# Identity products on TensorE in eleven of its pauses, in a one-core NSA and retention layer

## The chip, the core and the metric

The kernel runs on 1 core of a Trainium2 chip. The metric is the device time of one execution in microseconds (us), as the median of several runs. All times below are us unless marked ns. "PE" is TensorE, "PEld" its weight loads, "DVE" VectorE, "ACT" ScalarE, "POOL" GpSimd and "SP" SyncE. L374 is line 374 of the kernel.

## What is computed

One layer of a decoder for a prompt of 1024 tokens and 8 sample tokens, width 1024, all in float32:

```python
hp = rmsnorm(xp, ln1)                                   # 1024 + 8 rows of 1024
q, gt, rows, win, rq, rk, rv, rg = project(hp, w_in)    # 1024 x 3352
o_nsa = compressed + selected + window attention, gated # 8 heads, 2 key groups
o_r = retention in chunks of 128, normed, gated         # 8 heads
xp = xp + concat(o_nsa, o_r) @ w_out
xp = xp + swiglu(rmsnorm(xp, ln2), w_gate, w_up, w_down)   # 2816 wide
y = rmsnorm(xp, ln_f)
```

Each of the 8 samples also reads 2048 cached tokens (16 pages), compresses them in blocks of 32, and attends to the compressed, the selected and the window rows. For the prompt, with 1024 tokens, every block is among the selected ones, so that branch is a causal attention.

## The kernel before

The work goes through six stages in a row. Each is one block (`nc.Block()`), in which every engine has its own list of instructions; at the end of a block all engines wait for each other, and then start the next.

1. `stage_project(..., 0, 4)`: norms and transposes the input, and projects the four retention chunks of columns. Each product is made of three float32r matmuls of a high and a low half (`split_products`, L374). The retention itself is computed beside it, a step or two behind.
2. `stage_project(..., 4, NCH)`: the chunks "kv", "win" and "q" (7 chunks of 9 row tiles in all, `NI = 63`). The tensor program runs `n` from `n0` to `n1 + 2`: the product of tile `n`, the transposes (L738) of tile `n - 1` after its rotary step (`roped`).
3. `stage_sequences`: sequence 0 is the prompt, 1 to 8 the samples. A step of the tensor program runs `compress(q, 0)`, `values(q - 2)`, `scores(q - 1)`, `compress(q, 1)`. `compress` (wait for the POOL copy `b_grouped`) transposes token rows (L998) and multiplies them with the compression weights (L1017); `compressed(q)` (L1035, L1040) is the second product; `values(q)` waits for the scaled scores (`b_scaled`, DVE L1292), transposes them (L1049) and multiplies them with the values (L1058). After the last sequence `retention()` transposes the retention output (L975, L980). POOL's last work in this stage is `prepare_attention` (L818, L811), which makes the masks (`c_masks`) and the first padded queries of the next stage.
4. `stage_attention`: the prompt's three branches, 192 units, in an order written out beforehand (`EVENTS_C`): "S" is the scores of a unit (L1471, and a mask product L1474), "T" transposes its probabilities (L1488), "V" multiplies them with values (L1500). Scores run three units ahead: the list begins S 0, S 1, S 2, T 0, S 3. The "mix" turns (L1482) transpose the summed output of a row tile; the last one is alone at the end.
5. `stage_mix_out`: the product with `w_out` (L374), whose halves ACT (L379), DVE and POOL (L383) make at the start, then the second norm, its transposes (L1669), and the split of these.
6. `stage_feed_forward`: SwiGLU in three parts, again by L374, and the last norm. The first weights are split by ACT (L379) and POOL (L383) at its start.

The tensor program of the attention begins with these lines, and goes down the list:

```python
pe.wait_ge(s["c_masks"], 4)
for what, i in EVENTS_C:
    if what == "S":
```

PE works its list in order: what stands ahead of a wait is done before that wait is looked at. The kernel's other functions that the change touches follow.

Of the kernel before, what the change touches and what calls it, by code (L numbers as in the profile page):

```python
# [24 lines left out]
P = 128  # L25
# [3 lines left out]
NB_SEQ = 8  # L29
# [4 lines left out]
NT = 9  # L34
# [340 lines left out]
    return done  # L375


def round_to_hi(act, hi, x):
    return act.activation(hi, x, ACT.Copy)  # L379

# [8 lines left out]
def stage_project(nc, s, m, io, first, end):  # L389
# [19 lines left out]
    with nc.Block() as block:  # L409
# [279 lines left out]
        @block.tensor  # L689
        def _(pe):  # L690
            pe.wait_ge(s["ident_in"], 16)

            def turn_half(i, half):

                r = rows(i)
                pe.wait_ge(s["h_done"], i + 1)
                wait(pe, "hT_lo", 2 * i + half)
                for k in range(4 * half, 4 * half + 4):
                    done = pe.transpose(m.banks[:, 0, P * (k % 4):P * (k % 4) + r],
                                        m.xt[i % 2][0:r, k * P:(k + 1) * P], m.ident[0:r, 0:r])  # L700
                done.then_inc(s["turned"], 1)

            if first == 0:
                turn_half(0, 0)
                turn_half(0, 1)
            for n in steps:
                if n < n1:
                    kind, ch, t = CHUNKS[n // NT], n // NT, n % NT
                    r = rows(t)
                    if n < NT:  # L710
                        pe.wait_ge(s["hT_lo"], 2 * n + 2)
                    wait(pe, "raw_done", n - 1)
                    for k in range(KT):
                        if n + 1 < NT and k in TURN_STEPS:
                            wait(pe, "tkept", turns_before(n - 1))
                            turn_half(n + 1, TURN_STEPS.index(k))
                        if t == 0:
                            pe.wait_ge(s["aw_lo"], KT * ch + k + 1)
                        last_mm = split_products(pe, m.banks[0:r, 6 + n % 2, 0:WIDTH[ch]],
                                                 [x[:, k, t * P:t * P + r] for x in m.hT],  # L720
                                                 [w[:, 0:WIDTH[ch]] for w in m.wk[k]], k == 0, k == KT - 1)
                        if t == NT - 1 and ch + 1 < end and k < KT - 1:
                            last_mm.then_inc(s["w_used"], 1)
                    last_mm.then_inc(s["proj_done"], 1)
                k = n - 1
                if here(k) and turns(k):
                    kind, t = CHUNKS[k // NT], k % NT
                    r = rows(t)
                    pe.wait_ge(s["roped"], k + 1)
                    wait(pe, "tkept", turns_before(k))  # L730
                    if n + 1 < NT:
                        pe.wait_ge(s["hT_lo"], 2 * n + 4)
                    if kind == "q":
                        src, cols = m.qp[k % 2], [0, 128, 256, 384]
                    else:
                        src, cols = m.raw[k % NRAW], [256] if kind == "kv" else [0] if kind == "win" else [0, 128]
                    for i, at in enumerate(cols):
                        last = pe.transpose(m.banks[:, 0, P * i:P * i + r], src[0:r, at:at + P], m.ident[0:r, 0:r])  # L738
                    last.then_inc(s["tturned"], 1)
                k = n - 2  # L740
                if here(k) and is_ret(k):
                    j = ret_before(k)
                    pe.wait_ge(s["tkept"], turns_before(k) + 1)
                    wait(pe, "att_masked", j)
                    for h2 in range(2):
                        at = slice(64 * h2, 64 * h2 + 64)
                        last = pe.matmul(m.banks[:, 1 + h2, 0:P], m.rT[j % 2][at, 1, :], m.rT[j % 2][at, 0, :],
                                         start=True, stop=True)
                    last.then_inc(s["att_done"], 1)
                k = n - 3  # L750
                if here(k) and is_ret(k):
                    hp, t, j = CHUNKS[k // NT][1], k % NT, ret_before(k)
                    v = m.raw[k % NRAW][:, 256:384]
                    pe.wait_ge(s["att_masked"], j + 1)
                    pe.wait_ge(s["kd_done"], j + 1)
                    wait(pe, "state_done", j)
                    for h2 in range(2):
                        at = slice(64 * h2, 64 * h2 + 64)
                        o = m.banks[:, 3 + h2, 0:HD]
                        pe.matmul(o, m.att[j % 2][:, h2, :], v[:, at], start=True, stop=(t == 0))  # L760
                        if t > 0:
                            pe.matmul(o, m.qd[j % 2][at, :], m.state[hp][at, :], start=False, stop=True)
                    pe.matmul(m.banks[:, 5, 0:P], m.kd[j % 2], v, start=True, stop=True).then_inc(s["o_done"], 1)
# [65 lines left out]
def stage_sequences(nc, s, m, io):  # L829
# [19 lines left out]
    with nc.Block() as block:  # L849
# [102 lines left out]
        def _(pe):  # L952
# [32 lines left out]
            def compress(q, kv):  # L985
                nch = chunks_of(q)
                nb = nch - 1
                pe.wait_ge(s["b_grouped"], 2 * q + kv + 1)

                def turn_rows(i):  # L990
                    u = TURN_AT["kv"[kv], q, i]
                    free_turn_bank(pe, u)
                    for x in range(4):
                        g, half = divmod(x, 2)
                        if q or half == 0:
                            t = HCH * half + 2 * i
                            src = m.cmpg[:, kv, g, t:t + 2, :].rearrange("p t d -> p (t d)")
                            last = pe.transpose(m.banks[:, u % 2, P * x:P * x + P], src, m.ident)  # L998
                    last.then_inc(s["b_turned"], 1)

                turn_rows(0)
                turn_rows(1)
                if kv == 0 and q:
                    compressed(q - 1)
                done = 2 * q + kv
                if q == 0 and kv:
                    pe.wait_ge(s["b_w_in1"], 48)
                wait(pe, "b_gelu", 2 * done)
                for i in range(4):
                    if i in (1, 2):  # L1010
                        turn_rows(i + 1)
                    if done == 0 and i % 2 == 0:
                        pe.wait_ge(s["b_w_in0" if i else "b_w_first"], 96 if i else 64)
                    pe.wait_ge(s["b_kept_act"], kept_by(TURN_AT["kv"[kv], q, i] + 1, False))
                    for k in (i, 4 + i, 8 + i, 12 + i):
                        for mt in range(2):
                            last = pe.matmul(m.banks[:, 2 + mt, 0:2 * nb], m.w1[kv][:, k, P * mt:P * mt + P],  # L1017
                                             m.XT[:, k % 8, :, k // 8:k // 8 + nb], start=(k == 0), stop=(k == 15))
                    if i == 0 and kv == 1 and 1 <= q - 1:
                        if 1 <= q - 2:  # L1020
                            turn_output(q - 2)
                        importance(q - 1)
                last.then_inc(s["b_hidden"], 1)
                if q == 0:
                    position_bias(kv)
                    pe.wait_ge(s["b_bias_kept"], kv + 1)
# [16 lines left out]

            def values(q):

                pe.wait_ge(s["b_scaled"], q)
                wait(pe, "b_vc_kept", q + 2 if q + 1 <= NB_SEQ else q + 1)
                for i in range(21):
# [376 lines left out]
def stage_attention(nc, s, m, io):  # L1425
# [25 lines left out]
    with nc.Block() as block:  # L1451
# [6 lines left out]

        @block.tensor
        def _(pe):  # L1460
            pe.wait_ge(s["c_masks"], 4)
            for what, i in EVENTS_C:
                if what == "S":
                    t, hh, g, br = UNITS[i]
                    pe.wait_ge(s["c_queries"], 2 * t + 2)
# [10 lines left out]
                elif what == "T":  # L1476
                    wait(pe, "c_kept_dve", copied_before(i - 1, True))
                    wait(pe, "c_kept_act", copied_before(i - 1, False))
                    if TURNS_C[i][0] == "mix":
                        pe.wait_ge(s["c_osum"], TURNS_C[i][1] + 1)  # L1480
                        for x in range(4):
                            last = pe.transpose(m.banks[:, 5 + i % 2, P * x:P * x + P], m.osum[:, P * x:P * x + P], m.ident)  # L1482
# [134 lines left out]
def stage_mix_out(nc, s, m, io):  # L1617

    wait = s.wait
    with nc.Block() as block:  # L1620
# [26 lines left out]

        @block.tensor
        def _(pe):
            for i in range(NT + 1):  # L1650
                if i < NT:
                    r = rows(i)
# [10 lines left out]
                if i >= 1:  # L1663
                    j = i - 1
                    r = rows(j)
                    pe.wait_ge(s["d_h"], j + 1)
                    wait(pe, "h2_lo", j - 1)
                    for k in range(KT):
# [85 lines left out]
def stage_feed_forward(nc, s, m, io):  # L1754
# [19 lines left out]
    with nc.Block() as block:  # L1774
# [33 lines left out]
        @block.tensor  # L1808
        def _(pe):

            for phase, n, at, is_e, e_before in ph_pairs:
                nf = PARTS[phase // 2][1]
                with pe.Fori(0, n) as p:
# [227 lines left out]
```

## Time and profile before

| | |
|---|---|
| time, median of 3 runs | 2212.46 (2211.5 to 2213.88) |
| the profiled execution's own time | 2213.31 |
| its span, first to last instruction | 2211.6 |
| mean granted TensorE clock over the span | 0.974 of 2.4 GHz |
| busy: PE, PEld, DVE, ACT, POOL | 95%, 82%, 35%, 27%, 21% |
| 16 DMA engines, mean | 60 GB/s |

A page of the profile gives busy times, the chain of work that ended last and the costliest groups. The table of windows gives the busy time of each engine in a stretch and the clock that TensorE was granted there, as a share of 2.4 GHz: 1.00 is 2.4 GHz and 0.50 is 1.2 GHz. In a timeline a row is one run of like instructions: start, length, engine, line, operation, output and input, count, and in brackets the idle time ahead of it with what ended it. A row's length reaches to the modelled end of its last matmul.

### The profile page before, as it was taken

The page shows a single profiled execution, that of the slowest core. Times are in us where ns is not written, and L with a number is a line of the kernel's source. Part 1 is how long each engine was busy: PE and PEld are TensorE (multiplying, and loading weights), DVE is VectorE, ACT ScalarE, POOL GpSimd, SP SyncE. Part 2 cuts the span into 40 slices and gives each one's busy share as a digit, 9 for nine tenths or more (in the row PEclk, how much of TensorE's full clock was granted, in tenths as well). Part 3 has the DMA queues.
Part 4 walks back from the last instruction along what each step waited for, and adds up shares of the span by engine and source line. Part 5 has one row for each costly group of instructions (what it writes and reads, how often), then busy time and mean ns, then how long its engine had stood idle before and what let it go on. Part 6 is the DMA issues. An engine that isn't in the chain of part 4 may idle for free. (4 is left out here: it accounts for less than half of the span.)

```text
span 2211.6 us, 34591 instructions
## 1 busy us (share of the span) xinstructions
PE 2095.4 (95%) x12669; PEld 1812.5 (82%) x12669; DVE 772.1 (35%) x1454; ACT 599.4 (27%) x1269; POOL 459.7 (21%) x433
## 2 busy tenths in 40 slices
PE   6999989978999999699999989899999999999998
PEld 5777768856776777488888868699999999999987
DVE  5544433554344444455444453301111011111015
ACT  4310112112333333265444442222110111111112
POOL 0111112212223321210000002133321333223330
PEclk9999989988999999699999989999999999999999
DMA  5211102047886773020000002121111111111123
GB/s 176 68 58 39 39 26 84 30 103 123 112 108 103 100 100 52 24 68 1 1 1 1 1 29 106 66 75 43 45 48 47 48 47 43 43 51 44 45 69 116
DMA packets 159455, 131.89 MB, mean 60 GB/s; under 512 B 15257, under 2 KB 147050, under 8 KB 159010
## 3 DMA queue, kind: packets, MB, share of 16 engines
q1 hardware_dynamic: 155234, 121.85, 23.7%
q0 software_dynamic: 4096, 8.40, 2.2%
q8 instruction: 76, 1.25, 0.2%
q14 instruction: 49, 0.40, 0.1%
HBM read 117.85 MB, written 16.55 MB: 61 GB/s over the span
## 5 line engine op out<-in xcount | busy, mean ns | idle before, releaser
L374 PE MATMUL banks<-halves 128*128 128x344 f32 (+4 forms) x5184 | 855.8, 327 | 12.6 <-POOL halves L383 12.6
L374 PEld LDWEIGHTS banks<-halves 128*128 128x128 f32 (+1 forms) x5184 | 821.2, 188 | 43.1 <-issue 7.5
L383 POOL TENSOR_TENSOR halves<-core,halves 128x1024 fp32r<-128x1024 f32 (+1 forms) x143 | 243.8, 1712 | 641.4 <-ACT halves L379 491.4
L374 PE MATMUL banks<-hidden 128*128 128x512 f32 (+3 forms) x1512 | 349.7, 387 | 9.1 <-DVE hidden L383 9.1
L374 PEld LDWEIGHTS banks<-hidden 128*128 128x128 f32 (+1 forms) x1512 | 254.7, 179 | 77.6 <-issue 9.7
L1017 PE MATMUL banks<-arena 128*128 128x254 f32 (+1 forms) x1152 | 248.4, 372 | 11.2 <-ACT arena L1148 7.1
L1017 PEld LDWEIGHTS banks<-arena 128*128 128x128 f32 x1152 | 208.8, 194 | 37.4 <-issue 6.2
L379 ACT ACTIVATE halves<-core 128x1024 fp32r<-128x1024 f32 (+1 forms) x85 | 88.1, 1047 | 388.4 <-PE banks L374 369.6
L1929 DVE TENSOR_TENSOR core<-banks,core 128x344 f32<-128x344 f32 x66 | 34.0, 516 | 440.6 <-PE banks L374 440.6
L1500 PE MATMUL banks<-kept,arena 128*128 128x64 f32 (+1 forms) x1184 | 172.9, 277 | 6.4 <-ACT arena L1532 4.2
L1500 PEld LDWEIGHTS banks<-kept,arena 128*128 128x128 f32 (+1 forms) x1184 | 151.1, 191 | 20.6 <-issue 16.9
L1471 PE MATMUL banks<-kept,arena 128*128 128x128 f32 (+4 forms) x720 | 161.2, 342 | 0.9 <-PEq L849 0.9
L1517 ACT ACTIVATE arena<-banks,arena 128x63 f32<-128x63 f32 (+8 forms) x192 | 109.5, 571 | 166.9 <-DVE arena L1570 149.7
L1570 DVE TENSOR_REDUCE arena<-banks 128x1 f32<-128x640 f32 (+4 forms) x184 | 102.4, 558 | 128.1 <-PE banks L1474 126.4
L1471 PEld LDWEIGHTS banks<-kept,arena 128*128 128x128 f32 x720 | 116.6, 192 | 32.6 <-issue 16.2
L930 POOL DMA_DIRECT2D arena<-in_cache_kv x128 | 67.8, 530 | 235.4 <-PE banks L1058 209.7
L1488 PE MATMUL banks<-core,arena 128*128 128x128 f32 (+1 forms) x592 | 109.7, 280 | 0.2 <-ACT arena L1517 0.2
L561 POOL TENSOR_TENSOR retention<-core,retention 128x256 f32<-128x256 f32 (+1 forms) x36 | 30.3, 841 | 261.4 <-ACT core L544 261.4
L1576 DVE COPY arena<-banks 63x128 f32<-63x128 f32 (+4 forms) x129 | 59.5, 461 | 62.3 <-PE banks L1488 61.2
L1148 ACT ACTIVATE arena<-banks 128x512 f32<-128x512 f32 (+1 forms) x72 | 39.7, 577 | 147.5 <-PE banks L998 147.0
L629 DVE TENSOR_TENSOR retention<-core,retention 128x128 f32<-128x128 f32 (+1 forms) x72 | 37.6, 564 | 119.9 <-ACT core L544 119.9
L1880 ACT ACTIVATE core<-banks 128x344 f32<-128x344 f32 x66 | 30.2, 458 | 175.1 <-PE banks L374 175.0
(203 smaller groups left out, 1791.2 us busy)
## 6 DMA issues: line engine op xcount, KB each, us to landing
core<-in_cache_kv SPq DMA_DIRECT2D x128, 128.0 KB, 5.5
core<-in_w_gate SPq DMA_DIRECT2D x22, 512.0 KB, 3.8
core<-in_w_up SPq DMA_DIRECT2D x22, 512.0 KB, 3.7
core<-in_x_prompt SPq DMA_DIRECT2D x16, 512.0 KB, 3.4
arena<-in_cache_kv SPq DMA_DIRECT2D x128, 64.0 KB, 5.1
arena<-in_cache_kv POOLq DMA_DIRECT2D x128, 64.0 KB, 3.9
retention<-in_w_in SPq DMA_DIRECT2D x16, 448.0 KB, 6.2
core<-in_w_down SPq DMA_DIRECT2D x16, 448.0 KB, 3.6
```

The costliest lines, as they stand in the source:

```text
L374: done = pe.matmul(out, left[a], right[b], start=(first and i == 0), stop=(last and i == 2))
L379: return act.activation(hi, x, ACT.Copy)
L383: return engine.tensor_tensor(lo, x, hi.bitcast(F32), ALU.subtract)
L930: pool.dma_start(m.selv[16 * at:16 * at + 16, half, :, :], io.pool[bass.ds(page[pg], 1), :, :, 384:512].rearrange("a c t n -> (a c) t n")) ...
L1017: last = pe.matmul(m.banks[:, 2 + mt, 0:2 * nb], m.w1[kv][:, k, P * mt:P * mt + P], m.XT[:, k % 8, :, k // 8:k // 8 + nb], start=(k == 0), ...
L1148: act.activation(m.XT.rearrange("p (h j) g c -> p j h g c", h=2)[:, i, :, :, 0:nch], m.banks[:, u % 2, :].rearrange("p (g c h) -> p h g c" ...
L1471: last = pe.matmul(out[:, lo:hi], m.qz[t % 2][:, hh, g, :], keys[:, lo:hi], start=True, stop=not mask)
L1488: last = pe.transpose(m.banks[0:w, 5 + i % 2, P * x:P * x + P], m.prob[u % 4][:, P * (first + x):P * (first + x) + w], m.ident)
L1500: last = pe.matmul(m.banks[:, 7, HD * (u % 8):HD * (u % 8) + HD], m.pts[i % 3][0:w, P * x:P * x + P], v[0:w, 64 * g:64 * g + 64], start=(f ...
L1517: act.activation(m.prob[i % 4][:, 0:width(i)], scores_of(i, width(i)), ACT.Exp, bias=m.nmax[:, i % 8:i % 8 + 1], accum_out=m.sums[UNITS[i] ...
L1570: dve.tensor_reduce(peak, out, AX.X, ALU.max, negate=True).then_inc(s["c_max"], 1)
L1576: dve.tensor_copy(m.pts[i % 3][0:w, 0:P * n], m.banks[0:w, 5 + i % 2, 0:P * n]).then_inc(s["c_kept_dve"], 1)
```

## The change

A helper issues `n` products of the identity with itself, without waits, into a part of PSUM that nothing reads at that time. It is called in eleven lines, at thirteen places of the run, with 288 products in all:

| place | stage | ahead of | products |
|---|---|---|---|
| A | 2 | the first product | 18 |
| B | 2 | the last transposes | 14 |
| C | 3 | `compress(0, 0)` | 18 |
| D | 3 | its products, after two groups of transposes | 16 |
| E | 3 | `compress(1, 0)` | 30 |
| F | 3 | `values(7)` | 26 |
| G | 3 | `values(8)` | 38 |
| H | 4 | the first scores (S 0) | 38 |
| I | 4 | the first transposes (T 0) | 18 |
| J | 4 | the last "mix" transposes | 18 |
| K | 5 | the first product | 22 |
| L | 5 | the last transposes | 14 |
| M | 6 | the first product | 18 |

The letters are this document's. The diff, without its blank lines and context:

```diff
+def keep_busy(pe, m, bank, n):
+    for _ in range(n):
+        pe.matmul(m.banks[:, bank, 0:P], m.ident, m.ident, start=True, stop=True)
 # stage_project, tensor
             if first == 0:
                 turn_half(0, 0)
                 turn_half(0, 1)
+            else:
+                keep_busy(pe, m, 1, 18)
...
+                    if n == n1 == NI:
+                        keep_busy(pe, m, 1, 14)
                     pe.wait_ge(s["roped"], k + 1)
 # stage_sequences, compress(q, kv)
+                if q < 2 and kv == 0:
+                    keep_busy(pe, m, 6, 30 if q else 18)
                 pe.wait_ge(s["b_grouped"], 2 * q + kv + 1)
...
                 turn_rows(0)
                 turn_rows(1)
+                if q == 0 and kv == 0:
+                    keep_busy(pe, m, 6, 16)
 # values(q)
+                if q + 2 not in SEQS_B:
+                    keep_busy(pe, m, 2, 26 if q < NB_SEQ else 38)
                 pe.wait_ge(s["b_scaled"], q)
 # stage_attention, tensor
+            keep_busy(pe, m, 7, 38)
             pe.wait_ge(s["c_masks"], 4)
             for what, i in EVENTS_C:
+                if (what, i) == ("T", 0):
+                    keep_busy(pe, m, 7, 18)
...
                     if TURNS_C[i][0] == "mix":
+                        if TURNS_C[i][1] == TP - 1:
+                            keep_busy(pe, m, 0, 18)
                         pe.wait_ge(s["c_osum"], TURNS_C[i][1] + 1)
 # stage_mix_out, tensor
+            keep_busy(pe, m, 7, 22)
             for i in range(NT + 1):
...
+                    if j == NT - 1:
+                        keep_busy(pe, m, 2, 14)
                     pe.wait_ge(s["d_h"], j + 1)
 # stage_feed_forward, tensor
+            keep_busy(pe, m, 7, 18)
             for phase, n, at, is_e, e_before in ph_pairs:
```

## Rows read from the trace of the kernel before

**Rows 1.** Windows: stretch, its length, busy time (and instructions) per engine, TensorE's clock, DMA.

```profile
317.70:322.70 5.00, 4.98 (x12) 3.98 (x13) 4.09 (x7) 2.72 (x6) 0.00 (x0) 0.50 0.19 73
891.70:899.60 7.90, 7.90 (x47) 6.25 (x48) 1.72 (x3) 0.00 (x0) 0.00 (x0) 0.50 0.01 2
...
950.00:1300.00 350.00, 343.86 (x2596) 295.57 (x2595) 166.63 (x327) 171.53 (x499) 26.66 (x19) 1.00 0.02 6
1321.10:1326.30 5.20, 5.20 (x12) 4.12 (x13) 5.20 (x5) 3.79 (x5) 0.00 (x0) 0.50 0.64 210
1438.30:1442.30 4.00, 4.00 (x14) 4.00 (x15) 0.00 (x0) 0.00 (x0) 2.07 (x1) 0.50 1.06 366
476.50:500.20 23.70, 21.29 (x132) 12.77 (x130) 7.67 (x8) 3.78 (x10) 0.00 (x0) 1.00 0.52 71
```

**Rows 2.** Timeline, weight loads of float32 products 126 columns wide, 463 to 474.

```profile
464.95 3.49 PEld L1017 LDWEIGHTS banks<-arena 128*128 128x128 f32 x16 [4.47 <-DMA arena<-in_cmp_w_k]
...
471.15 2.98 PEld L1017 LDWEIGHTS banks<-arena 128*128 128x128 f32 x26
```

**Rows 3.** Timeline, start and end of stage 2.

```profile
316.15 4.27 ACT L379 ACTIVATE hidden<-core 128x512 fp32r<-128x512 f32 x8 [12.58 <-PEq L409]
...
317.72 2.90 PE L374 MATMUL banks<-hidden 128*128 128x512 f32 x6 [4.39 <-DVE hidden L383]
...
457.38 0.56 PE L738 MATMUL banks<-core 8*128 8x8 f32 x4 [3.58 <-DVE kept L652]
```

**Rows 4.** Timeline, stage 3 from the end of sequence 0, 498 to 535.

```profile
506.49 3.73 POOL L945 COPY arena<-core 128x2048 f32<-128x2048 f32 x2 [44.81 <-DMA core<-in_cache_kv]
...
508.49 1.94 PE L998 MATMUL banks<-core,arena 128*128 128x128 f32 x8 [7.58 <-issue]
...
527.87 0.29 ACT L1206 ACTIVATE core<-core 64x1 f32<-64x1 f32 x1 [5.07 <-DVE core L1249]
...
531.21 3.96 PE L1017 MATMUL banks<-arena 128*128 128x254 f32 x10 [2.62 <-ACT arena L1148]
```

**Rows 5.** Timeline of PE, first and last rows of `values(6)`, `values(7)` and `values(8)`.

```profile
852.03 1.47 PE L1049 MATMUL banks<-core,arena 8*128 8x8 f32 x21 [0.22 <-DVE arena L1292]
...
858.19 1.03 PE L1058 MATMUL banks<-core 128*8 128x128 f32 x8
...
891.68 2.41 PE L1049 MATMUL banks<-core,arena 8*128 8x8 f32 x21 [6.33 <-DVE arena L1292]
...
901.45 1.03 PE L1058 MATMUL banks<-core 128*8 128x128 f32 x8
...
928.67 2.38 PE L1049 MATMUL banks<-core,arena 8*128 8x8 f32 x21 [9.63 <-issue]
...
937.97 1.03 PE L1058 MATMUL banks<-core 128*8 128x128 f32 x8
```

**Rows 6.** Timeline, POOL's masks in stage 3 and PE's first work in stage 4.

```profile
917.49 1.07 POOL L818 CAST arena<-arena 128x504 bf16<-128x504 f32 x3
...
940.46 0.41 PE L1471 MATMUL banks<-kept,arena 128*128 128x63 f32 x2 [0.85 <-PEq L849]
...
941.83 0.32 PE L1488 MATMUL banks<-core,arena 128*63 128x128 f32 x1 [0.25 <-ACT arena L1517]
```

**Rows 7.** Timeline, end of stage 4 and start of stage 5.

```profile
1314.51 1.09 PE L1482 MATMUL banks<-core,arena 128*128 128x128 f32 x4 [4.60 <-DVE arena L1599]
...
1316.52 7.68 ACT L379 ACTIVATE halves<-core 128x1024 fp32r<-128x1024 f32 x8 [0.29 <-PEq L1451]
...
1321.10 15.18 PE L374 MATMUL banks<-halves 128*128 128x512 f32 x55 [5.50 <-POOL halves L383]
```

**Rows 8.** Timeline, end of stage 5 and start of stage 6.

```profile
1432.64 1.02 PE L1669 MATMUL banks<-core 8*128 8x8 f32 x8 [3.50 <-DVE core L1736]
...
1434.57 2.00 ACT L379 ACTIVATE halves<-core 128x1024 fp32r<-128x1024 f32 x2 [0.59 <-PEq L1620]
...
1438.29 6.01 PE L374 MATMUL banks<-halves 128*128 128x344 f32 x25 [4.64 <-POOL halves L383]
```

## The prediction, made before the changed kernel ran

> **What bounds the kernel now.** I read the busy times of the page first: PE is busy 95% of the span and no other engine more than half, so time is lost only where PE waits or runs slowly. The table of windows shows the second kind. TensorE's clock is granted at 1.2 GHz in some stretches, each behind a pause: 5.0 us at the start of stage 2, 7.9 in `values(7)`, 5.2 at the start of stage 5, 4.0 at that of stage 6 [rows 1]. Everywhere in between it is at 2.4 GHz, and PE is packed: 343.9 of 350 us in the attention [rows 1]. A delay of PE there is therefore paid in full. Then I read the timeline around each of the thirteen places, with three questions: when does PE get there, what ends its pause, and does the work behind the pause set anything?
>
> **The price of a product.** A float32 product is recorded as two matmuls (the first scores, one product, stand as x2 [rows 6]), so 288 products are 576 matmuls. Nearest in kind are the compression products, 126 columns wide: 3.49/16 = 0.218 us each at 1.2 GHz, 2.98/26 = 0.115 at 2.4 GHz [rows 2]. So 38 products take 8.7 us at the full clock, 30 take 6.9, 26 take 6.0, 22 take 5.1, 18 take 4.1 (7.8 at the half one), 16 take 3.7 and 14 take 3.2. They are in PE's list ahead of the wait: a pause that is longer hides them, a shorter one is lengthened.
>
> The Trainium skill ("TensorE: Matmul & The Clock Gate", section "Back-to-back issue gap") gives about 81 ns for a pair of weight load and matmul 128 wide. By that the sum below would be about -1 us in place of +4.2, an estimate from that page; the rows of this kernel's own float32 pairs, at 115 ns, decide against it.
>
> **A, start of stage 2: +2.3.** PE can begin when the stage does, at 316.15; the first real product starts at 317.72, held by the halves that DVE makes [rows 3]. The pause left is 1.6 us, and the clock is already low. In the rows the low clock lasted 4.0 to 5.2 us from the start of dense work [rows 1]. In 4.0 us 18 of the 36 matmuls are done and the rest need 2.0; in 5.2 us 24, and 1.4. They end at 322.2 to 322.7; I take 322.5. The real work starts 4.8 us late, and what it is spared is half of 5.0 us: 2.5. So +2.3 (2.0 to 2.6; +3.8 if all 36 run at 1.2 GHz). Halves that are ready by then don't help: PE needs longer for them than DVE.
>
> **B and L, the last transposes of stages 2 and 5: 0.** 3.2 us stand in pauses of 3.58 and 3.50 [rows 3, 8]; four and eight narrow transposes behind them gain at most some 0.2. Without that cover each would cost its 3.2.
>
> **C, D, E, sequence 0 and the first compression: 0 (0 to +1).** C and D together are 7.8 us, of which 4.5 fall into the wait for the weights [rows 2], and the first products after them, now at 1.2 GHz, run faster. What remains is late by one or two us, and PE then idles 7.6 us until POOL's copy at 506.5, which waits for a DMA that no PE work holds back [rows 4]. E's 6.9 us fit there. The work behind E gains some 2 us, and loses it: ACT is held until 527.9 by DVE (L1249), and PE goes on at 531.2 after ACT, with 2.6 us of idle time that just becomes longer [rows 4]. That wait is what is late next, and it swallows a small delay as well.
>
> **F, `values(7)`: -3.6.** 6.0 us stand in a pause of 6.33. With the clock up, the same 21 transposes and 42 products took from 852.03 to 859.22, 7.2 us; here from 891.68 to 902.48, 10.8 [rows 5]. The scores of sequence 8 follow, then DVE's chain to the next `values`; all of it moves up.
>
> **G, `values(8)`: -3.4.** 8.7 us stand in a pause of 9.63. The row sequence takes 10.3 us (928.67 to 939.0) [rows 5]; at the full clock at most 7.2, as `values(6)` also holds transposes that this one lacks: -3.1 at least, -3.8 at most. The stage ends behind it, so it is paid out in full.
>
> **H, start of the attention: +8.7.** There is no pause here. The masks it waits for are finished by POOL at 918.6, 22 us earlier; PE's 0.85 us of idle time is the start of the stage, and its first scores come at 940.46 [rows 6]. 76 matmuls go ahead of them, and ACT and DVE have nothing until then. Clock at 2.4 GHz (G has kept it up): 8.7; at 1.2 GHz 16.6 at most.
>
> **I, ahead of T 0: +3.1.** 4.1 us in a pause of 0.25 [rows 6] is 3.85. ACT and DVE finish two more units meanwhile, which may give back something over 1 us, hence 2.5 to 3.9. PE's attention is packed, so nothing later gives it back.
>
> **J, the last mix: -0.4.** 4.1 in 4.60 [rows 7]; the four transposes run at the full clock, 1.09 to about 0.6.
>
> **K, start of stage 5: -1.4.** The stage starts at 1316.5; 5.1 us end at 1321.6, 0.5 later than the first product does now [rows 7]. Spared is half of 5.2 us [rows 1]: -2.1. But between J's products and K's PE has only four transposes in about 2.5 us, and the clock may fall first. Then 4.0 to 5.2 us go at 1.2 GHz, which adds 47% of them (1 - 0.115/0.218), 1.9 to 2.4: -0.2 to +0.3. I weigh the first somewhat higher.
>
> **M, start of stage 6: -1.1.** From 1434.5, 4.1 us end at 1438.7, 0.4 late [rows 8]; spared is half of 4.0: -1.6, or +0.3 to +0.8 if the clock fell between L and M.
>
> **The sum**: +2.3 - 3.6 - 3.4 + 8.7 + 3.1 - 0.4 - 1.4 - 1.1 = **+4.2 us**. Eight places gain or cost nothing, and what they gain, 9.9 us, is less than A, H and I cost, 14.1. Against the profiled execution's 2213.3 that is 2217.5. That execution stood 0.85 above the median of the runs, so I predict 2212.5 + 4.2 = 2216.7. With every term at its better end the sum is about 0, with every term at its worse one (low clock at F, K and M too) about +11. A measurement of this kernel can tell some 0.2%, 4.4 us, from no change, and the forecast lies just under that.
>
> **Rivals.**
> - *Slower by more: the clock falls in the short waits at the stage ends, before the products begin.* Then they start at 1.2 GHz, as at A. It decides at F, K and M, where the margin is 0.3 us or none: each pays 1.9 to 2.4. Sum: 4.2 + 2.0 (F) + 1.5 (K) + 1.6 (M) = +9.3, 2221.8. For it: PE's work ahead of K and M is thin. Against it: PE comes to F straight from products. Wholly or in part: 0.18.
> - *Faster: the attention does wait at its start.* If PE's wait for the masks ended late, H would be hidden and the sum -4.5, 2208.0. Against it: POOL's row ends 22 us before [rows 6]. For it: only that the kernel has the wait. 0.06.
> - *The change doesn't do what it says: identity products don't hold the clock*, having one value per row. Then all 576 go at 0.218, and F, G and H alone cost 5 + 7 + 16.6: above 2250. Against it: products with a single weight column, which use the array even less, held 2.4 GHz for 23.7 us (the last of [rows 1]). 0.03.
> - *The pairs are quicker.* The narrow transposes of `values(6)` went at 1.47/21 = 0.070 us each [rows 5]. At that pace H costs 3.4 less, I 1.6, and A, K and M 1.7 together: -2.5, 2210.0. Against it: those move 8 columns, not 128. 0.06.
>
> **How the numbers follow.** The forecast's own mechanism has 0.67; its range, 2212 to 2220, lies on both sides of the bound: 0.42 below it, 0.24 above, 0.01 on the fast side. With the rivals: faster 0.07, the same 0.48, slower 0.45. The range for 8 in 10, 2211 to 2223, takes in the quick pairs and most of the low clock.
>
> **What would show it.** The changed profile should show PE's weight loads of `keep_busy` at about 0.115 each; the clock at 1.00 through `values(7)` and `values(8)`, with L1049 at 1.5 in place of 2.4; the first L1471 some 9 us behind the stage's start, and L1488 another 4 to 5 behind; the start of stage 2 at 0.50 under identity products, and its first L374 after 6 us of them; and the wait of PE on ACT near 531 still there, longer. I am wrong if PE reaches H while something else is late there, if the first products at F, K or M run at 0.218, or if the attention, once late, catches up.

## The result, and the profile after

The changed kernel took 2220.64 us (median of 8 runs, 2216.47 to 2224.21), the kernel before 2213.60 in the same session (8 runs, 2211.50 to 2214.99): a ratio of 1.0034, with a 95% interval of 1.0023 to 1.0045. So it is slower, by 7.0 us between the medians and by 7.5 (5.1 to 10.0) by the ratio; the forecast was +4.2. The profiled execution took 2219.84, its span is 2218.2, and its mean granted clock rose from 0.974 to 0.991. The clock did what it was meant to do, and the kernel is slower all the same.

All engines meet at the end of each stage, so the stages can be compared one by one; their lengths are the distances between those meetings in the two profiled executions:

| stage | before | after | difference | predicted |
|---|---|---|---|---|
| 1 | 316.07 | 317.41 | +1.3 | 0 |
| 2 (A, B) | 142.52 | 145.10 | +2.6 | +2.3 |
| 3 (C to G) | 481.61 | 477.94 | -3.7 | -7.0 |
| 4 (H, I, J) | 376.24 | 386.41 | +10.2 | +11.4 |
| 5 (K, L) | 117.99 | 115.68 | -2.3 | -1.4 |
| 6 (M) | 777.16 | 775.56 | -1.6 | -1.1 |

Nothing of the change lies in stage 1: there the clock fell 3 us earlier, at 305.9 in place of 309.1, which is a difference between two executions (in the twelve profiles of this study stage 1 took 315.7 to 318.2). Without it the profiles differ by +5.2, where +4.2 was predicted.

First the clock. These are windows of the changed kernel, in the columns of [rows 1]:

```profile
305.90:322.90 17.00, 12.60 (x49) 10.94 (x50) 7.93 (x21) 4.27 (x8) 0.00 (x0) 0.50 0.14 36
462.60:530.00 67.40, 62.78 (x440) 50.98 (x441) 31.11 (x27) 12.15 (x27) 6.75 (x4) 1.00 0.82 154
534.60:541.40 6.80, 4.61 (x11) 3.78 (x12) 6.73 (x4) 2.52 (x5) 4.90 (x1) 0.50 0.01 4
881.90:899.90 18.00, 16.60 (x129) 15.07 (x128) 9.67 (x15) 7.45 (x12) 0.00 (x0) 1.00 0.28 35
899.90:903.30 3.40, 3.40 (x18) 2.23 (x17) 1.39 (x2) 0.00 (x0) 0.00 (x0) 0.50 0.00 0
...
940.50:949.10 8.60, 8.54 (x76) 8.57 (x77) 0.00 (x0) 0.00 (x0) 0.00 (x0) 1.00 0.88 201
950.00:1318.00 368.00, 361.52 (x2754) 311.65 (x2751) 174.82 (x354) 181.97 (x540) 26.70 (x19) 1.00 0.02 6
1327.00:1332.10 5.10, 5.10 (x45) 5.10 (x46) 3.40 (x2) 5.10 (x6) 2.46 (x1) 1.00 0.33 100
1442.50:1446.70 4.20, 4.05 (x37) 4.08 (x37) 0.00 (x0) 2.00 (x2) 2.87 (x2) 1.00 0.71 223
```

The starts of stages 5 and 6 now run at 2.4 GHz, where [rows 1] has 0.50. The start of stage 2 is still low, as forecast. From 462.6 to 530.0, around C, D and E, the clock is up all the time; in the kernel before it was low there from 455.9 to 469.6 and from 503.7 to 513.9. In `values(7)` the clock stays up through F's products and falls all the same at 899.9, for 3.4 us, right behind the 21 transposes of 8 columns.

Another stretch of low clock in the kernel before lies in the attention. The 1.00 of the 350 us in [rows 1] is a mean that hides it:

```profile
967.90:971.30 3.40, 3.40 (x17) 2.89 (x17) 0.43 (x1) 0.85 (x3) 0.00 (x0) 0.50 0.00 0
```

Then the places, in the timeline of PE (A, F, G, H and I, J, K, M from top to bottom):

```profile
317.52 6.87 PE L381 MATMUL banks<-core 128*128 128x128 f32 x36 [2.86 <-PEq L415]
324.14 2.11 PE L374 MATMUL banks<-hidden 128*128 128x512 f32 x8
...
891.48 6.02 PE L381 MATMUL banks<-core 128*128 128x128 f32 x52
897.98 1.47 PE L1065 MATMUL banks<-core,arena 8*128 8x8 f32 x21 [0.48 <-DVE arena L1308]
...
901.25 4.66 PE L1074 MATMUL banks<-arena,core 128*8 128x128 f32 x32
...
923.59 8.75 PE L381 MATMUL banks<-core 128*128 128x128 f32 x76 [0.38 <-ACT core L1155]
932.59 1.47 PE L1065 MATMUL banks<-core,arena 8*128 8x8 f32 x21 [0.25 <-DVE arena L1308]
...
940.56 8.72 PE L381 MATMUL banks<-core 128*128 128x128 f32 x76 [0.70 <-PEq L859]
949.12 0.33 PE L1490 MATMUL banks<-kept,arena 128*128 128x63 f32 x2
...
950.01 4.24 PE L381 MATMUL banks<-core 128*128 128x128 f32 x36
954.08 0.27 PE L1509 MATMUL banks<-core,arena 128*63 128x128 f32 x1
...
1325.37 0.66 PE L1503 MATMUL banks<-core,arena 128*128 128x128 f32 x4 [0.43 <-DVE arena L1620]
...
1326.96 5.15 PE L381 MATMUL banks<-core 128*128 128x128 f32 x44 [0.94 <-PEq L1467]
...
1442.65 4.26 PE L381 MATMUL banks<-core 128*128 128x128 f32 x36 [0.99 <-PEq L1641]
```

H is the plainest. In [rows 6] the first scores stand at 940.46, where now 76 matmuls of 0.115 us run, and the scores follow at 949.12. From the meeting of the engines to T 0 it was 1.6 us and is 13.6. At F and G the rows read the other way: 6.02 and 8.75 us of products, and behind them only 0.48 and 0.25 of idle time are left, where [rows 5] had 6.33 and 9.63. The transposes take 1.47 there in place of 2.4.

Last the place that was put at nothing, C to E, in the timeline of all engines:

```profile
504.65 6.96 PE L381 MATMUL banks<-core 128*128 128x128 f32 x60 [0.26 <-ACT arena L1143]
...
519.85 0.19 DVE L1254 TENSOR_SCALAR core<-core 64x64 f32<-64x64 f32 x1 [31.99 <-DMA arena<-in_const]
...
533.45 0.29 ACT L1222 ACTIVATE core<-core 64x1 f32<-64x1 f32 x1 [8.54 <-DVE core L1265]
...
536.79 5.97 PE L1031 MATMUL banks<-arena 128*128 128x254 f32 x16 [6.09 <-ACT arena L1164]
```

The wait of PE on ACT grew from 2.62 [rows 4] to 6.09. Part of that is PE's gain ahead of it; but the chain of DVE that ACT waits for (L1254 to L1265) also began later, 57.3 us behind the stage's start in place of 55.7.

### The profile page after: what moved, and what is told of

Read it like the earlier page. It is cut to its first block and busy times, and to the rows that moved or that the text cites. A ratio compares the mean times of both kernels' runs of the same rounds, so it can differ in the third digit from the quotient of the medians.

```text
span 2218.2 us, 35743 instructions
## 1 busy us (share of the span) xinstructions
PE 2145.8 (97%) x13245; PEld 1866.0 (84%) x13245; DVE 771.3 (35%) x1454; ACT 599.8 (27%) x1269; POOL 460.4 (21%) x433
## 5 line engine op out<-in xcount | busy, mean ns | idle before, releaser
L1954 DVE TENSOR_TENSOR core<-banks,core 128x344 f32<-128x344 f32 x66 | 34.1, 517 | 438.9 <-PE banks L374 438.9
L1538 ACT ACTIVATE arena<-banks,arena 128x63 f32<-128x63 f32 (+8 forms) x192 | 109.7, 572 | 174.2 <-DVE arena L1591 148.7
```

Of the source, the lines that this page charges most:

```text
L1538: act.activation(m.prob[i % 4][:, 0:width(i)], scores_of(i, width(i)), ACT.Exp, bias=m.nmax[:, i % 8:i % 8 + 1], accum_out=m.sums[UNITS[i] ...
```

## The experiments

Each kernel was compared with the kernel before in its own session; "before" took 2213.8, 2212.9, 2214.0 and 2212.6 there.

**The attention without H and I.**

```diff
-            keep_busy(pe, m, 7, 38)
...
-                if (what, i) == ("T", 0):
-                    keep_busy(pe, m, 7, 18)
```

> The changed kernel without H and I. The account by places says that these two cost 8.4 + 3.6 us at the start of stage 4, with 1 to 2 us given back by the rest of the stage, so this runs 10 to 11 us below the changed kernel, near 2210, some 0.15% below the kernel before, and stage 4 lasts 375 to 376 us (376.2 before, 386.4 changed). The rival, that the other places cost as well and only look hidden, says 2213.6 or above. All outputs are complete.

Measured: 2208.40 (median of 12), ratio 0.9982 (0.9965 to 0.9999). Stage 4 went from 386.4 to 377.35. So H and I cost 2220.6 - 2208.4 = 12.2 us by the medians, and without them the change is a gain. Stage 4 is only 9.1 shorter in the profiles, as this execution has a stretch of low clock there that the changed kernel has not:

```profile
967.30:974.10 6.80, 6.80 (x34) 6.22 (x35) 1.63 (x5) 2.57 (x10) 0.00 (x0) 0.50 0.01 2
```

The run with 40 products further down, also without H and I, has no such stretch, and its stage 4 took 374.3, which is 12.1 less than 386.4. But two of the twelve runs stood at 2220.3 and 2223.0, ten between 2206.0 and 2210.1. The granted clock of the two is 0.983, that of the ten 0.990 or 0.991.

**H alone.** The kernel before, with `keep_busy(pe, m, 7, 38)` ahead of the attention's first wait.

> The kernel before with H alone (38 products ahead of the first scores). The account by places: +8.4 to +8.7 us, 2222, as there is no pause at H and nothing later in the attention gives it back. The rival, that the attention has slack on PE, says +6.6 or less (the 1.8 us that stage 4 was longer by less than H and I together, all given back by slack). If PE waited for the masks there: 0.

Measured: 2220.52 (6 runs, 2219.84 to 2221.87), ratio 1.0030 (1.0019 to 1.0042). That is +6.7 by the medians, the rival's number and not the account's; the profile decides between them. In it S 0 is 8.4 us later behind the stage's start, and the transposes T 20 are still 8.3 later, so the list gives nothing back there. Stage 4 is only 6.9 longer, since the low clock that the kernel before shows at 967.9 for 3.4 us does not come. From T 20 to the end of the stage that is worth 1.5.

**F and G alone.**

> The kernel before with F and G alone. The account by places: stage 3 shorter by 5.6 to 7.2 us (F 2.0 to 3.6, G 3.6), 2207. The rival, that the shortfall of stage 3 (3.7 us gained where 7.0 were forecast) is F's and G's own, as the clock falls again behind the narrow transposes, says 3.7, 2210.

Measured: 2224.54 (5 runs, 2219.02 to 2225.37), ratio 1.0038 (1.0025 to 1.0051): a miss, by its sign. Stage 3 was 2.6 us shorter, less than either reading expected: `values(1)` began 1.6 later behind 6.8 us of low clock near 531, and from `values(7)` to the stage's end 4.2 were gained. Stage 4 took 388.67, 12.4 more than before. Two windows of this kernel's attention show why:

```profile
941.50:975.60 34.10, 34.10 (x162) 30.18 (x162) 12.90 (x49) 16.04 (x69) 3.98 (x3) 0.50 0.36 100
976.00:1010.00 34.00, 33.60 (x283) 30.68 (x282) 19.48 (x47) 19.97 (x75) 3.99 (x3) 1.00 0.01 1
```

The clock fell 2.6 us behind the start of the stage and stayed at 1.2 GHz for 34.1 us, with PE busy all the time: 162 matmuls, where the next 34 us hold 283. The attention's start has two courses, then, and the profile of the kernel before shows the good one. The granted clock of all five runs, 0.972 to 0.974, lies close to that of the profiled one, 0.972, so they probably all took the long one. That was not foreseen: H is a cost, and perhaps also an insurance.

**C, D and E alone.**

> The kernel before with C, D and E alone. My forecast's step says 0 to +1 us. The rival of the trace: E lets PE reach its wait on ACT near 530 earlier, so that the pause there is longer, the clock lower for longer behind it (6.8 us in place of 3.4), and the step costs 0.7 to 1.6. A third: stage 3 varies by 1 to 2 us from run to run with the landing of its loads, then this is the same as before within the interval and the start of ACT's L1206 moves with the DMA, with and without C, D and E.

Measured: 2217.16 (11 runs, 2211.90 to 2219.78), ratio 1.0010 (1.0002 to 1.0019), so +2.2 us (0.4 to 4.2) and not nothing; stage 3 is 3.4 longer. Timeline of this kernel:

```profile
516.37 0.19 DVE L1248 TENSOR_SCALAR core<-core 64x64 f32<-64x64 f32 x1 [30.13 <-DMA arena<-in_const]
...
529.32 1.90 POOL L951 COPY arena<-core 128x2048 f32<-128x2048 f32 x1 [18.87 <-DMA core<-in_cache_kv]
...
529.49 1.79 DVE L1258 TENSOR_TENSOR core<-core 64x64 f32<-64x64 f32 x1
...
531.57 0.29 ACT L1216 ACTIVATE core<-core 64x1 f32<-64x1 f32 x1 [8.46 <-DVE core L1259]
```

The chain begins 57.4 us behind the stage's start, held by the load that it waits for, and is then just late enough to fall behind a copy of POOL: the small product L1258 takes 1.79 us in place of 0.2, and ends when the copy does (529.32 + 1.90). Both delays go to ACT, and from there to PE. POOL's copy waits for a DMA, so which of the two comes first can differ between executions.

**F, G, J, K, L and M**, that is all places that gain, without A to E, H and I.

> The changed kernel without A, B, C, D, E, H and I: F, G, J, K, L and M are left, the places that the traces show to gain. By the account of the places, stage 3 is 3 us shorter than in the kernel before, stage 5 2.3 and stage 6 1.6, and the rest is the same: about 2206.5 against 2213.5. The rival is the chain seen in the run with F and G alone: with F and G in place and no H, the clock falls right behind the start of the attention and stays at 1.2 GHz for some 30 us; then stage 4 is about 388 us and not 376, and the time about 2218.5. Which it is shows in stage 4 alone.

Measured: 2206.57 (12 runs), ratio 0.9975 (0.9954 to 0.9995), in two groups: seven runs between 2201.9 and 2206.6, five between 2214.2 and 2217.8. The granted clock divides them in the same way, 0.984 to 0.988 and 0.978 to 0.981. Both cases of the expectation occur in one kernel. The profiled one is of the second group, with stage 4 at 387.4:

```profile
935.80:963.10 27.30, 27.30 (x132) 23.93 (x130) 9.91 (x40) 12.66 (x57) 1.23 (x2) 0.50 0.47 128
963.20:990.00 26.80, 25.54 (x209) 23.29 (x208) 13.72 (x38) 15.29 (x59) 2.82 (x2) 0.94 0.00 1
```

**The same with four small products** around the thin stretch between `values(8)` and T 0:

```diff
             def turn_output(q):
+                if q == NB_SEQ:
+                    keep_busy(pe, m, 2, 1)
                 pe.wait_ge(s["o_kept"], q)
...
+                if q == NB_SEQ:
+                    keep_busy(pe, m, 2, 2)
...
+                if (what, i) == ("T", 0):
+                    keep_busy(pe, m, 7, 1)
```

> The run above plus three products around the last transposes of values(8) and one ahead of T 0 (in place of I's 18). If what H buys is only that PE has no thin stretch between values(8) and the attention, then four products, 0.5 us, buy it as well: no low clock at the start of the attention, stage 4 at 375 to 377 us, about 2206. If it takes H's 8.7 us of dense work, this kernel behaves as the one without them: stage 4 at 388 wherever the fall comes there, about 2218.

Measured: 2205.65 (12 runs, 2201.32 to 2208.89), ratio 0.9961 (0.9945 to 0.9977). No run is in the upper group, and stage 4 took 374.2. The window of its first 32 us has the full clock:

```profile
938.30:970.00 31.70, 29.89 (x253) 26.49 (x254) 18.73 (x67) 20.79 (x93) 3.99 (x3) 1.00 0.43 117
```

In the timeline of PE the products stand around the transposes of `turn_output(8)` (L1074) and ahead of T 0:

```profile
936.77 0.49 PE L381 MATMUL banks<-core 128*128 128x128 f32 x2
937.22 0.22 PE L1074 MATMUL banks<-core,arena 8*128 8x8 f32 x1
937.37 0.71 PE L381 MATMUL banks<-core 128*128 128x128 f32 x4
938.53 0.41 PE L1485 MATMUL banks<-kept,arena 128*128 128x63 f32 x2 [0.45 <-PEq L855]
...
939.50 0.44 PE L381 MATMUL banks<-core 128*128 128x128 f32 x2
```

So eight matmuls, at 0.115 each 0.9 us, seem to buy what H buys with 8.7. Five of twelve runs were in the upper group without them and none of twelve with them; if both kernels had one rate, so uneven a split would come up in some 2% of cases. The eight runs of the next kernel, which has the four products too, show no upper group either. Which of the four is needed was not tried.

**A moved, and the wait near 531 filled**, on top of the last kernel. The six products stand at the end of stage 1, ahead of the meeting of the engines.

```diff
+            else:
+                keep_busy(pe, m, 1, 3)
...
+            if first == 0:
+                keep_busy(pe, m, 1, 6)
...
+                if done == 3:
+                    keep_busy(pe, m, 6, 11)
                 wait(pe, "b_gelu", 2 * done)
```

> The run above plus A moved (6 products at the end of stage 1, ahead of the barrier, and 3 at the start of stage 2, in place of 18 behind it) and 11 products in PE's wait on ACT near 531. If a start of a stage is low only because PE pauses at the barrier, stage 2 is 1 to 2.5 us shorter than the 142.5 of the kernel before, and the first products behind the wait near 531 run at 2.4 GHz, 1.6 us less: about 2202.5 with the clock kept in the attention. If the clock has fallen before stage 1 ends, as it does in the last 10 us of it in both profiles, six products don't raise it: stage 2 is then 142.5 to 143.5, and the time 2204.5 to 2206.

Measured: 2201.88 (8 runs, 2195.31 to 2206.11), ratio 0.9939 (0.9918 to 0.9960). This is the lowest median of the study: 11.0 us under the kernel before in its session, by the ratio 13.5 (8.9 to 18.1). Its interval overlaps that of the last kernel. Its windows at A and at the wait:

```profile
305.60:322.70 17.10, 15.11 (x51) 12.58 (x52) 8.03 (x21) 4.27 (x8) 0.00 (x0) 0.50 0.13 35
...
529.00:536.00 7.00, 5.95 (x39) 5.39 (x38) 6.93 (x5) 3.66 (x8) 4.88 (x1) 1.00 0.02 4
```

The moved products did not raise the clock: it is low until 322.7 with them, as it is in [rows 1]. That is the second reading of the expectation, though neither of its numbers came out: stage 2 took 141.72, which lies between the two ranges, and the time is near the first's 2202.5. The kernel two above, with nothing at A, had 141.87 in stage 2, so A is worth nothing here; its moved form only costs less than the 2.6 us of 18 products. At the wait the clock held; it held there in the profile of the kernel two above as well, which has no products in that wait, so one profile of each doesn't show what the eleven did.

**E alone.**

> E alone, 30 products. In the kernels with C, D and E the chain of DVE in stage 3 began 57.1 to 57.4 us behind the stage's start, in those without 55.7 to 56.0, and an instruction fetch of 16 KB lay inside the landing of the load that it waits for. If the fetch does it, the place of the fetch is set by how many instructions stand ahead: with 30 products in place of 64 it moves, the chain begins at 55.6 to 56.1, and stage 3 is within 0.7 us of the 481.6 of before. If it is the products of E themselves that lie beside the landing, the chain begins at 57.0 to 57.5 again, and stage 3 is 1.5 to 3.5 us longer.

Measured: one run, 2224.40; stage 3 took 479.68, 1.9 less than before and in neither range, stage 4 387.9, again with the low clock at its start, from 941.5 for 27.3 us. The kernel has no F and G, so that course comes without them too. The chain of DVE began at 56.25, in neither range, with an instruction fetch at 53.9 inside the landing; in the run with F, G, J, K, L and M it began at 56.9 without one. So the fetch is not shown to be what delays the chain.

**C, D and E with the wait on ACT filled**, first with 40 products and then with 21, on the kernel without H and I.

```diff
+                if done == 3:
+                    keep_busy(pe, m, 6, 40)
                 wait(pe, "b_gelu", 2 * done)
```

> The changed kernel without H and I, plus 40 products in PE's wait on ACT near 531 (6.1 us long in the changed kernel). It is to tell what C, D and E cost. In the profiles so far everything from values(1) to values(7) runs at one pace, and values(1) begins 148.3 us behind the stage's start in the kernel before, where the low clock behind that wait lasted 3.4 us; at 149.8 to 150.3 in the kernels without C and D where it lasted 6.8; at 147.7 and 148.0 in two that had none; at 150.6 with C, D and E and 6.8. Theory: some 1.8 us of C, D and E's apparent 2.4 are that low clock, which comes without them as well, and only about 0.5 is theirs. Then with the wait filled the clock stays up and values(1) begins at 148.0 to 148.8; the time falls from 2208.4 to some 2206.5. Rival: C, D and E delay the chain of DVE and ACT by 2 us or more by themselves; then values(1) begins at 150 or later whatever the clock, and the time is 2208 or more.

Measured: 2208.43 (12 runs, three of them at 2218.5 to 2223.1), ratio 0.9994 (0.9977 to 1.0010). It tells little: a product is two matmuls, 0.23 us, and the 40 took 9.1 and ran past the wait.

> The run with 40 products again, with 21 of them. A product is two pairs, 0.23 us, so 40 took 9.2 us and outlasted the wait of 6.1 by some 3; 21 take 4.8 and fit. The theory and its rival stand as before: if some 1.8 us of what C, D and E seem to cost are the low clock behind this wait, values(1) begins 147.9 to 148.8 us behind the stage's start, and the time is 2205.5 to 2207; if C, D and E delay the chain of DVE and ACT by 2 us or more by themselves, it begins at 150 or later with the clock up, and the time is 2208 or more.

Measured: 2207.52 (12 runs, three of them at 2219.0 to 2221.2), ratio 0.9993 (0.9977 to 1.0009); `values(1)` began at 150.28 with the clock up. The time lies between the two readings. By the start of `values(1)` the rival is right in this execution. The timeline shows why:

```profile
530.56 4.85 PE L381 MATMUL banks<-core 128*128 128x128 f32 x42
...
532.97 1.79 DVE L1266 TENSOR_TENSOR core<-core 64x64 f32<-64x64 f32 x1
...
535.05 0.29 ACT L1224 ACTIVATE core<-core 64x1 f32<-64x1 f32 x1 [10.11 <-DVE core L1267]
...
538.39 3.67 PE L1033 MATMUL banks<-arena 128*128 128x254 f32 x16 [2.97 <-ACT arena L1166]
```

The products end, PE still waits 2.97 us, and the 1.79 us of DVE are there again; without that, `values(1)` would have begun at about 148.7, within the theory's range (an estimate from 150.28 less 1.57). All twelve profiles together separate the parts (us behind the stage's start; the low clock is the one behind this wait):

| kernel | chain begins | chain ends | low clock | `values(1)` | from the end |
|---|---|---|---|---|---|
| before | 55.65 | 69.17 | 3.4 | 148.29 | 79.1 |
| H alone | 56.04 | 69.55 | 6.8 | 150.11 | 80.6 |
| F and G alone | 55.84 | 69.36 | 6.8 | 149.84 | 80.5 |
| four small products | 56.04 | 69.53 | 6.8 | 150.12 | 80.6 |
| E alone | 56.25 | 69.78 | 6.8 | 150.27 | 80.5 |
| F, G, J, K, L, M | 56.91 | 70.44 | none | 147.98 | 77.5 |
| A moved, 11 products | 56.58 | 70.11 | none | 147.66 | 77.5 |
| C, D, E alone | 57.39 | 72.47 | 6.8 | 151.64 | 79.2 |
| changed | 57.34 | 70.82 | 6.8 | 150.66 | 79.8 |
| without H, I | 57.07 | 70.57 | 6.8 | 150.63 | 80.1 |
| C, D, E, 21 products | 57.68 | 72.74 | none | 150.28 | 77.5 |
| C, D, E, 40 products | 56.59 | 70.07 | none | 150.84 | 80.8 |

With no low clock `values(1)` follows the chain's end by 77.5 in the three kernels whose products end in time (the 40 don't); a low clock adds 1.6 to 3.1. So of the 2.4 us that the profile of the changed kernel loses ahead of `values(1)`, 1.65 are the chain and 0.7 the clock. Not all of that is shown to be C, D and E. The chain begins at 55.65 to 56.91 in the seven kernels without C and D and at 56.59 to 57.68 in the five with them, 56.2 and 57.2 on average, so by these averages about 1.0 is theirs; the two ranges meet. The 1.6 of the late DVE product come on top in two of the five, and in none of the seven. The low clock is 6.8 long in three kernels that have nothing new ahead of this wait (H alone, F and G alone, four small products), so its length differs between executions. From `values(1)` to `values(7)` all kernels run at one pace, within 0.1 us, so what is lost by then stays lost. Why the load lands later when C and D are there isn't settled.

## Why the prediction came out right

The number held (2216.7, with 2211 to 2223; measured 2220.6), and its sign and its main term are right. It held by its wide range: 2220.6 is just above the 2212 to 2220 that the forecast gave its own mechanism, and +7.0 us is more than the +4.2 of the sum. It lies nearer to the 2221.8 of the first rival, but that mechanism did not occur (below). That the sum fits to 1 us in the profiles is partly errors that cancel, and partly luck of the profiled execution at G and M. Two slips change nothing in the sum: by its own terms ten places gain or cost nothing, not eight, and four small products (in the later expectation) are 0.9 us and not 0.5.

- **H: +8.7.** Measured 8.4, by the distance of S 0 from the stage's start, and confirmed by the run with H alone. The reading that PE waits there for nothing, since POOL's masks are 22 us old, is what the prediction turned on.
- **I: +3.1.** T 20 is 12.05 us later than before, 8.4 of it H's, so I costs 3.65. The give-back of 0.75 that the prediction took off failed; packed PE gives nothing back.
- **J and the attention: -0.4.** The stage gave back 1.9 from T 20 on. The low clock of 3.4 us at 967.9 is worth 1.5 of it; J is the rest. The prediction had read that "everywhere in between" the clock is at 2.4 GHz, from a mean of 350 us that rounds to 1.00, and so had not priced it.
- **A: +2.3.** Measured +2.6 for stage 2. The products ran at 0.50 first, and the real work began 6.7 us behind the stage's start, where 6.35 was forecast.
- **C, D, E: 0 (0 to +1).** This step failed: +2.4 in the changed kernel, +2.2 (0.4 to 4.2) measured alone. I had PE's delay swallowed by the wait on ACT, and did not ask whether the chain that ends that wait would itself be late. It was, by 1.65 in the profile, of which about 1.0 is C's and D's by the averages above. The other 0.7 is a longer low clock, which other kernels show without C, D and E. Why the load of the chain lands later stays open.
- **F: -3.6.** `values(7)` to `values(8)` went from 36.99 to 34.61: -2.4. Mis-sized in this execution: the clock fell behind the products, for 3.4 us. The run without H and I has the same list in stage 3 and the same rows at F, and there the clock stayed up and the stretch took 33.33, 3.7 less than before, as forecast:

```profile
890.40:905.00 14.60, 14.12 (x133) 12.48 (x132) 4.54 (x12) 4.63 (x7) 0.15 (x1) 1.00 0.00 1
...
896.97 1.47 PE L1065 MATMUL banks<-core,arena 8*128 8x8 f32 x21 [0.48 <-DVE arena L1308]
```

In five of the eight profiles with F the clock fell there, in three it did not. What decides it is not shown. The stretch took 33.3 to 35.0 in the eight, and 34.5 to 37.2 in the four without F.
- **G: -3.4.** Measured -3.7, from `values(8)` to the stage's end (11.52 to 7.86). This is the better of two outcomes: three of the eight profiles with G have 7.86, five have 9.2 to 9.8, with 3.4 us of low clock near the end. F and G together gave -6.05 here, from `values(7)` to the stage's end, where 7.0 were forecast.
- **K: -1.4, M: -1.1.** Stage 5 is 2.3 and stage 6 is 1.6 shorter, the better ends of both: the clock was still up behind L's and J's products, and the cautious half of K's and M's terms was not needed. For K that is so in all seven profiles that have it, with stage 5 at 115.7. For M it is luck in part: in four of the seven stage 6 begins with 3.4 us of low clock under M's products, as in the run with F, G, J, K, L and M. There it took 777.0, where the kernel before had 777.2:

```profile
1437.50:1440.90 3.40, 3.40 (x19) 3.40 (x18) 0.00 (x0) 1.26 (x2) 3.00 (x2) 0.50 0.82 251
```

- **B and L: 0**, within the lengths of their stages.

Of the rivals, the fall of the clock in the short waits did not come in the profile of the changed kernel: the products at F, K and M took 6.02/52, 5.15/44 and 4.26/36, which is 0.116 to 0.118 us a matmul, and at F the clock fell behind them. In four of the experiments it came at M. The products at H took 8.72/76 = 0.115 us a matmul, so quicker pairs are out: the pair of 81 ns in the Trainium skill ("TensorE: Matmul & The Clock Gate", section "Back-to-back issue gap") isn't what these float32 pairs show.

What the prediction lacked altogether is the second course of the attention. It did not touch the sum: none of the 8 runs of the changed kernel, and none of the 6 with H alone, shows a second group. That H is what prevents it is likely and not shown, since the three kernels that are the changed one without H and I have it in only eight of 36 runs. But undoing H without something small in its place gave kernels with two times.

## What to carry to other kernels

Work that is there to keep the clock up has a price for each matmul and a place: it is free only where the engine's pause is longer than the work, and where it isn't, it costs what doesn't fit into the pause, in full in a packed stage. Size it by the pause, in the same rows that show the pause, and ask of the chain that ends the pause whether it can be late as well. Look at several executions before a clock is called held or a cause is named for its fall: the same list kept it in one profile and lost it in another, and a few products in the thin stretch ahead may be all that a place needs.

## What the runs showed of the chip that was not expected

- A stretch in which PE is never idle can stay at 1.2 GHz for 27 to 34 us: 162 matmuls in 34.1 us, PE busy for all of it, then the same list at 2.4 GHz. It was seen where the clock fell in the first microseconds of the attention, in the profiles of three kernels. Three of the 83 runs of the kernel before in the experiments' sessions, above 2222, are as long as that would make them; they have no profile, but their granted clock is 0.969 or 0.970 where the other 80 have 0.973 to 0.978. The Trainium skill ("TensorE: Matmul & The Clock Gate", section "What's actually happening") says that the clock follows how busy PE has been recently. If that is the busy time of a profile, these windows don't agree, so PE's busy time in a profile doesn't tell what the clock will do. What keeps it low there is not shown.
- The same rows can keep the clock or lose it. It fell at 899.9 in the changed kernel behind 21 transposes of 8 columns, with only 0.48 us of idle time ahead of them, and it stayed up behind the same rows in the run without H and I. The Trainium skill ("TensorE: Matmul & The Clock Gate", section "Part 4: PE-mode transpose") says that transposes don't count as busy for the clock in the same way as other matmuls. These rows can't tell, and a row of the changed kernel doesn't agree: from 916.60 PE had nothing but transposes of 128 columns (L985), and the clock rose under them.

```profile
916.60 6.21 PE L985 MATMUL banks<-core 128*128 128x128 f32 x32 [0.86 <-DVE core L1336]
...
916.90:920.30 3.40, 3.40 (x18) 2.80 (x17) 3.33 (x4) 1.94 (x4) 2.89 (x6) 0.50 0.35 107
920.30:923.60 3.30, 2.85 (x21) 1.83 (x19) 3.20 (x4) 2.93 (x6) 3.15 (x8) 0.99 0.22 68
```

- A small DVE instruction waits for the end of a POOL copy that began ahead of it: 0.2 us became 1.79 in two of the twelve profiles, where POOL's copy began 0.17 and 0.23 us ahead of it. The Trainium skill ("Trainium Architecture — The Big Picture", section "What this means for kernel authors") calls the port that the two share an exclusive lock; these rows agree.
